# Transposing the normalised tokens of layer 0 by DMA instead of on TensorE

## Chip, cores and metric

One Trainium2 chip, 8 cores; each core computes one batch element of 4096 tokens. The metric is the device time of the slowest core in microseconds (us), the median of the runs.

## The reference, cut to what matters

```python
D_MODEL = 1024; BATCH = 8; SEQ = 4096; DEPTH = 2; CTX_LEN = 256
A_W = 512; B_W = 512              # u, v, g_a, x_b, g_b: 512 columns each
...
for layer in range(DEPTH):
    shift, scale, gate = adaln(c[:, None, :], ada_w[layer], ada_b[layer])
    h = rms_norm(x, norm_g[layer]) * (1.0 + scale) + shift
    if layer % 2 == 0:
        y = mixer_ab(h, w_in_ab[i], v_norm_g[i], spatial_w[i], spatial_b[i], w_out_ab[i])
        ...                        # the same for the context tokens
        x = x + gate * y
    else:
        ...                        # windowed attention with context keys
return rms_norm(x, final_g)

def mixer_ab(h, w_in, v_g, s_w, s_b, w_out):
    z = h @ w_in
    u, v, g_a, x_b, g_b = jnp.split(z, [A_W, 2 * A_W, 3 * A_W, 3 * A_W + B_W], axis=-1)
    v = layer_norm(v, v_g).reshape(bsz, L // CHUNK, CHUNK, A_HEADS, A_HEAD_DIM)
    sv = jnp.einsum('bnphc,hqp->bnqhc', v, s_w) + s_b.T[:, :, None]
    y_a = u * sv.reshape(bsz, L, A_W) * jax.nn.silu(g_a)
    f = jnp.real(jnp.fft.fft2(xb, axes=(1, 3), norm='ortho'))
    y_b = f * jax.nn.silu(g_b)
    return jnp.concatenate([y_a, y_b], axis=-1) @ w_out
```

## The kernel before

Layer 0's sweep walks over 8 groups of 512 tokens (4 tiles of 128 x 1024). A tile is loaded, its mean square is taken on ScalarE, and VectorE scales it into `xn` (bf16, four buffers). TensorE transposes the four tiles of a group into PSUM in four "turns" of two 128-column blocks each, and VectorE reads them, applies the adaLN scale and shift, and writes `hT` (two buffers of 128 x 8 x 512). From `hT` TensorE then computes 20 projections of eight matmuls: xb and v (token-major), gb, ga and u (channel-major), and four small mixes. The list `S1` fixes the order in which every engine's program walks these steps: the turns of group m+1 stand between gb and the ga/u projections of group m (for group 1, behind the last two ga/u pairs of group 0), and the context tokens' work, the adaLN loads and products of layer 1 and the weight staging are strewn between the steps of the groups. The projections rotate through six PSUM banks, the turns through two others.

Of the kernel before, what the change touches and what calls it, by code (L numbers as in the profile page):

```python
# [8 lines left out]
ALU = mybir.AluOpType  # L9
# [171 lines left out]
def build(known):  # L181
    nc = bass.Bass("TRN2", target_bir_lowering=False)
    C = Count(nc, known[0])
    P = Banks(nc, known[1])
# [30 lines left out]
    AB = [M.t("AB%d" % i, [128, 2, 16]) for i in range(2)]  # L215
# [39 lines left out]
    xn = [r.t("xn%d" % i, [128, D], BF16) for i in range(4)]  # L255
# [3 lines left out]
    hT = [r.t("hT%d" % i, [128, 8, 512], BF16) for i in range(2)]  # L259
# [230 lines left out]
    def pe(e):  # L490
# [78 lines left out]
        for w, k in S1:  # L569
            if w == "turn":  # L570
                m, kp = k
                if kp == 0:
                    for j in range(4):
                        e.wait_ge(*C.at("xn", 4 * m + j))
                turn_pair((w,) + k, 4, xn, (2 * kp, 2 * kp + 1), 512)
            elif w == "xb":
                m, j = k // 4, k % 4
                if j == 0:
                    for kp in range(4):
                        e.wait_ge(*P.emptied(("turn", m, kp)))  # L580
                if k == 0:
                    weights(3)
                proj((w, k), hT[m % 2], win, 3, j * 128)
# [4 lines left out]
            elif w in ("gb", "ga", "u"):  # L588
                m, c = k
# [242 lines left out]
    def act(e):  # L832
# [7 lines left out]
        for w, k in S1:  # L840
            if w == "norm":
                e.wait_ge(*C.at("xl", k))
                if k >= 4:
                    e.wait_ge(*C.at("xn", k - 4))
                    e.wait_ge(*P.filled(("turn", k // 4 - 1, 3)))
                e.activation(out=xn[k % 4][:], in_=xt[k % 4][:], func=AF.Square, accum_out=ss[k % 4][:, 0:1]).then_inc(*C.done("sq", k))
            elif w == "xb":
                z, n = P.of((w, k))
                if k >= 3:
                    e.wait_ge(*C.at("stx", k - 3))  # L850
                e.wait_ge(*P.filled((w, k)))
                e.copy(out=xbo[k % 3][:], in_=P.f[z][:]).then_inc(P.free[z], 1)  # L852
                e.wait_ge(*P.emptied((w, k)))
                e.dma_start(out=d_xb.ap()[k * 128:(k + 1) * 128, :], in_=xbo[k % 3][:]).then_inc(*C.landed("stx", k, k % 3))
            elif w == "gb":
                i = 4 * k[0] + k[1]
                if i >= 3:
                    e.wait_ge(*C.at("sts", i - 3))
                silu((w,) + k, sgo[i % 3], 512)
                e.wait_ge(*P.emptied((w,) + k))  # L860
                e.dma_start(out=d_sgb.ap()[:, k[1], k[0] * 512:(k[0] + 1) * 512], in_=sgo[i % 3][:]).then_inc(*C.landed("sts", i, i % 3))
            elif w in ("ga", "cga"):
                i = sga_of[w, k]
                if i >= 2:
                    e.wait_ge(*P.emptied(u_key(i - 2)))
                else:
                    e.wait_ge(*P.filled(("modT", 0)))
                silu((w,) + k if w == "ga" else (w, k), sga[i % 2], 512 if w == "ga" else 256)
            elif w in ("gx", "gc"):
                l, cb = k  # L870
                z, n = P.of((w, l, cb))
                dst = gx1 if l else gx0 if w == "gx" else gc0
                if l:
                    e.wait_ge(*C.at("woutc", 7))
                e.wait_ge(*P.filled((w, l, cb)))
                e.copy(out=dst[:, cb * 512:(cb + 1) * 512], in_=P.f[z][:]).then_inc(P.free[z], 1)
            elif w in ("cnorm", "cfin"):
                l = 0 if w == "cnorm" else 1
                if l:
                    e.wait_ge(*P.emptied(("co", k, 0)))  # L880
                    e.wait_ge(*P.emptied(("co", k, 1)))
                    e.wait_ge(*P.filled(("cturn", 1)))
                else:
                    e.wait_ge(*C.at("cxl", k))
                e.activation(out=xd[k][:], in_=cxt[k][:], func=AF.Square, accum_out=ssc[k][:, 0:1]).then_inc(*C.done("sqc", (l, k)))
            elif w == "cxb":
                z, n = P.of((w, k))
                e.wait_ge(*P.filled((w, k)))
                e.copy(out=xbc[k][:], in_=P.f[z][:]).then_inc(P.free[z], 1)
            elif w == "cgb":  # L890
                silu((w, k), sgbc[k], 256)
            elif w == "dkv":
                z, n = P.of((w, k))
                e.wait_ge(*C.at("kd", k))
                e.copy(out=ap(Vc, k * 260, [[65, 4], [1, 64]]), in_=ap(P.f[z], 256, [[64, 4], [1, 64]])).then_inc(P.free[z], 1)
            elif w == "dkT":
                z, n = P.of((w, k))
                e.wait_ge(*P.filled((w, k)))
                e.copy(out=ap(kcT, k * 128, [[256, 2], [1, 128]]), in_=ap(P.b[z], 0, [[128, 2], [1, 128]])).then_inc(P.free[z], 1)
            elif w == "cz":  # L900
                z, n = P.of((w, k))
                e.wait_ge(*P.filled((w, k)))
                e.copy(out=ZT[k][:], in_=P.f[z][:]).then_inc(P.free[z], 1)
# [75 lines left out]
    def dve(e):  # L979
# [26 lines left out]
        def turned(key, l, xc, dst, ks, nt):  # L1006

            z, n = P.of(key)
            e.wait_ge(*C.at("mods", (l, xc)))
            e.wait_ge(*P.filled(key))  # L1010
            for i, k in enumerate(ks):
                o = e.tensor_scalar(out=dst[:, k, 0:nt], in0=P.b[z][:, i * nt:(i + 1) * nt], scalar1=AB[l][:, xc, k:k + 1],  # L1012
                                    scalar2=AB[l][:, xc, 8 + k:9 + k], op0=ALU.mult, op1=ALU.add)
            o.then_inc(P.free[z], 1)
# [29 lines left out]
        for w, k in S1:  # L1044
# [4 lines left out]
                    norm(7)  # L1049
            elif w == "turn":  # L1050
                m, kp = k
                if m >= 2:
                    e.wait_ge(*P.filled(("u", m - 2, 3)))
                turned((w,) + k, 0, 0, hT[m % 2], (2 * kp, 2 * kp + 1), 512)
            elif w == "v":
                m, j = k // 4, k % 4
                if j == 0 and 0 < m < 7:
# [360 lines left out]
    def sp(e):  # L1418
# [9 lines left out]
        def x_load(t):  # L1428
            e.dma_start(out=xt[t % 4][:], in_=d_x.ap()[t * 128:(t + 1) * 128, :]).then_inc(*C.landed("xl", t, t % 4))
# [23 lines left out]
        for w, k in S1:  # L1453
            if (w, k) == ("gb", (7, 3)):
                for j in range(29, 32):
                    e.wait_ge(*C.at("stx", j))
                e.wait_ge(*P.filled(("turn", 7, 3)))
                e.wait_ge(*P.filled(("u", 6, 3)))
                for jc in range(4):
                    for r2 in range(2):  # L1460
                        e.dma_start(out=ap(XR[jc], 0, [[1, 4096]], 64 * r2, 64),
                                    in_=bass.AP(d_xb, (32 * r2 + 8 * jc) * 512, [[64 * 512, 64], [1, 4096]])).then_inc(*C.landed("xrl", jc, jc))
            if w == "norm" and k < NT - 4:
                if k == 0:
                    e.wait_ge(*C.at("wl", 4))
                e.wait_ge(*C.at("xn", k))
                x_load(k + 4)
            elif w == "mix":
                i = 4 * k[0] + k[1]
                e.wait_ge(*C.at("ym", (w, k)))  # L1470
                e.dma_start(out=d_yT.ap()[:, k[1], k[0] * 512:(k[0] + 1) * 512], in_=ya[i % 3][:]).then_inc(*C.landed("sty", i, i % 3))
            elif w == "cxl":
                e.dma_start(out=cxt[k][:], in_=d_ctx.ap()[k * 128:(k + 1) * 128, :]).then_inc(*C.landed("cxl", k, k))
            elif w == "adal":
                l, cb = k
                s_ = slot_of(l, cb)
                if l == 0:
                    e.wait_ge(*C.at("wl", 2))
                    e.wait_ge(*P.filled(("ada", 0, cb - 4)))
                elif s_ < 14:  # L1480
                    e.wait_ge(*C.at("xnc", (1, 1)))
                else:
                    e.wait_ge(*P.filled(("ada", 1, ADA1[s_ - 14])))
                ada_load(l, cb)
            elif w in ("wol", "wlt"):
                i = k + {"wol": 0, "wlt": 8}[w]
                if 2 <= i < 10:
                    e.wait_ge(*C.at("wsx", i - 2))
                    e.wait_ge(*C.at("woutc", i - 2))
                elif i >= 10:  # L1490
                    e.wait_ge(*C.at("wot", i - 10))
                src = (d_wout0, d_wout1)[("wol", "wlt").index(w)]
                e.dma_start(out=stg[i % 2][:], in_=src.ap()[:, k * 1024:(k + 1) * 1024]).then_inc(*C.landed("wsl", i, i % 2))
                if w == "wlt" and k == 0:
                    e.dma_start(out=Arow1[:], in_=bass.AP(d_ngrow, D, [[0, 128], [1, D]])).then_inc(*C.landed("gbl", 0, 0))
# [122 lines left out]
```

## Time and profile before

| | before |
|---|---|
| time, median of 3 runs | 1250.08 us (1248.7 to 1252.42) |
| span of the profiled execution, slowest core | 1247.4 us (cores 1236.2 to 1247.4) |
| TensorE matmul busy | 1150.7 us, 92% |
| VectorE busy | 768.2 us, 62% |
| ScalarE busy | 621.9 us, 50% |
| GpSimd busy | 422.8 us, 34% |
| chain that ended last, share of TensorE | 84% |
| chain that ended last, share of DMA | 5% |
| granted TensorE clock of the slowest core | 0.980 |

The profiled execution's own time is its span of 1247.4 us, which stands within the spread of the timed runs to 0.1%. The sweep of layer 0 lies between about 60 and 425 us. Within it the turns' matmuls run from 98.9 to 416.7 us. Durations of single matmuls overlap, as they are pipelined; busy time divided by count is what one costs.

### The profile page before, as it was taken

Reading aid. Unit: us, or ns where it says so; the run is one execution under the profiler, and the core shown is the slowest. Engines: PE = TensorE matmul, PEld = TensorE weight load, DVE = VectorE, ACT = ScalarE, POOL = GpSimd, SP = SyncE. Lnnn points to the kernel's source line nnn. Section 1 sums busy time; section 2 is a strip of 40 time slices with the busy share of each in tenths; the row PEclk is TensorE's granted clock in tenths of the full one; section 3 lists DMA queues with packets and bytes.
Section 4 is the critical chain, followed back from the end, with each engine's and each line's share of the span. In section 5 each row is a group of like instructions: output and inputs, shape, how many; then the busy total and the mean of one; then the engine's idle time right before and its main releaser. Section 6 shows DMA issues by size and latency. Waiting matters only on the chain.

```text
span 1247.4 us, 29534 instructions; the slowest of 8 cores (1236.2 to 1247.4 us)
## 1 busy us (share of the span) xinstructions
PE 1150.7 (92%) x9425; PEld 588.5 (47%) x9560; DVE 768.2 (62%) x1445; ACT 621.9 (50%) x828; POOL 422.8 (34%) x512
## 2 busy tenths in 40 slices
PE   2698899997999998799999999999999999999997
PEld 0433354543445447344455454544554545444553
DVE  0324456643554446467777777777777777778775
ACT  1023231322212237147666676676666766766785
POOL 0213245521544220134334334233343342333432
PEclk9998899998998999899999999999999999999999
DMA  9997424447683867500212122121121121112101
GB/s 267 210 198 241 152 76 132 124 139 248 198 253 66 174 163 231 196 23 17 76 55 89 38 71 74 38 82 62 37 90 54 54 73 55 66 61 71 37 19 68
DMA packets 61650, 136.51 MB, mean 109 GB/s; under 512 B 6080, under 2 KB 40384, under 8 KB 55744
## 3 DMA queue, kind: packets, MB, share of 16 engines
q1 hardware_dynamic: 50272, 114.67, 29.3%
q0 software_dynamic: 2016, 11.57, 5.7%
q10 hardware_dynamic: 9216, 8.39, 2.1%
q8 instruction: 84, 1.38, 0.5%
q14 instruction: 62, 0.51, 0.1%
HBM read 112.62 MB, written 33.55 MB: 117 GB/s over the span
## 4 chain that ended last, share of the span: by engine, by line
PE 84%; DMA 5%; issue 4%; DVE 2%; SPq 2%; POOL 2%; ACT 1%; ACTq 0%; POOLq 0%; DVEq 0%
PE p L769 22%; PE p L539 11%; PE p L756 9%; PE p L827 9%; PE p L531 7%; PE p L793 7%; PE p L813 6%; PE p L739 4%; DMA xb_scratch<-s_xbo 2%; DMA s_awst<-ada_w 1%; PE p L506 1%; PE p L552 1%; PE p L515 1%; DMA sgb_scratch<-s_sgo 1%; DMA s_awstl<-ada_w 1%
## 5 line engine op out<-in xcount | busy, mean ns | idle before, releaser
L964 ACT ACTIVATE s_PT<-p 128x1024 bf16<-128x1024 f32 x316 | 310.1, 1025 | 77.2 <-PE p L793 77.1
L769 PE MATMUL p<-s_winc,s_hTl 128*128 128x512 bf16 x1217 | 287.8, 379 | 6.4 <-issue 4.4
L769 PEld LDWEIGHTS p<-s_winc,s_hTl 128*128 128x128 bf16 x1280 | 119.6, 98 | 143.1 <-issue 15.4
L539 PE MATMUL p<-s_hT,s_win 128*128 128x512 bf16 x746 | 177.2, 383 | 4.5 <-ACT s_sgo L836 2.2
L531 PE MATMUL p<-s_win,s_hT 128*128 128x512 bf16 x496 | 122.2, 394 | 9.8 <-DVE s_hT L1012 5.1
L1414 POOL TENSOR_TENSOR s_og<-s_on,s_sgl 128x512 bf16<-128x512 f32 x64 | 102.8, 1607 | 65.4 <-DVE s_on L1274 48.8
L827 PE MATMUL p<-s_wo,s_ogT 128*128 128x512 bf16 x506 | 119.5, 380 | 0.9 <-DVE s_sgl L1239 0.3
L539 PEld LDWEIGHTS p<-s_hT,s_win 128*128 128x128 bf16 x768 | 74.0, 99 | 93.0 <-issue 13.0
L1253 DVE TENSOR_TENSOR s_PT<-s_PT,s_maskb 128x1024 bf16<-128x1024 bf16 x124 | 115.3, 930 | 3.6 <-ACT s_PT L964 3.5
L1403 POOL TENSOR_TENSOR s_qr<-s_ra,s_rb 128x512 bf16<-128x512 f32 x64 | 87.9, 1373 | 84.4 <-DVE s_rb L1232 84.4
L756 PE MATMUL p<-s_wout,s_yTg 128*128 128x512 bf16 x455 | 112.4, 380 | 1.3
L531 PEld LDWEIGHTS p<-s_win,s_hT 128*128 128x128 bf16 x512 | 50.4, 101 | 72.0 <-issue 20.8
L813 PE MATMUL p<-s_Vp,s_PT 128*128 128x65 bf16 x1504 | 84.3, 193 | 0.0
L813 PE MATMUL p<-s_Vc,s_PT 128*128 128x65 bf16 x1024 | 82.8, 194 | 0.2
L1228 DVE TENSOR_TENSOR s_ra<-p,s_ropeT 128x512 f32<-128x512 f32 (+1 forms) x96 | 57.5, 599 | 40.3 <-PE p L769 35.2
L1332 POOL TENSOR_TENSOR s_ya<-s_svt,s_usg 128x512 bf16<-128x512 f32 x32 | 43.1, 1353 | 104.6 <-DVE s_svt L1092 100.0
L813 PEld LDWEIGHTS p<-s_Vp,s_PT 128*128 128x128 bf16 x1504 | 77.7, 97 | 0.0
L1197 DVE TENSOR_TENSOR s_x1t<-p,s_x1t 128x512 f32<-128x512 f32 x64 | 44.1, 689 | 50.9 <-PE p L756 50.8
L827 PEld LDWEIGHTS p<-s_wo,s_ogT 128*128 128x128 bf16 x512 | 46.3, 98 | 59.5 <-issue 13.0
L813 PEld LDWEIGHTS p<-s_Vc,s_PT 128*128 128x128 bf16 x1024 | 66.0, 97 | 15.8 <-issue 14.4
L1003 DVE TENSOR_SCALAR s_xn<-s_xt,s_ss 128x1024 bf16<-128x1024 f32 x32 | 32.6, 1018 | 60.9 <-POOL s_ss L1296 60.9
L852 ACT CAST s_xbo<-p 128x512 bf16<-128x512 f32 x32 | 18.6, 581 | 102.3 <-PE p L531 84.6
(167 smaller groups left out, 1761.4 us busy)
## 6 DMA issues: line engine op xcount, KB each, us to landing
s_xt<-x SPq DMA_DIRECT2D x32, 512.0 KB, 7.5
s_x1t<-x SPq DMA_DIRECT2D x32, 512.0 KB, 3.6
out<-s_x1t SPq DMA_DIRECT2D x32, 512.0 KB, 2.6
s_awst<-ada_w SPq DMA_DIRECT2D x12, 1024.0 KB, 12.3
s_awstl<-ada_w SPq DMA_DIRECT2D x12, 1024.0 KB, 8.6
s_yTg<-yT_scratch SPq DMA_DIRECT2D x15, 512.0 KB, 5.0
s_win<-w_in_ab POOLq DMA_DIRECT2D x5, 1024.0 KB, 18.1
s_winc<-w_in_c POOLq DMA_DIRECT2D x5, 1024.0 KB, 24.2
```

The costliest lines, as they stand in the source:

```text
L531: i = e.matmul(out=P.f[z][:], lhsT=h[:, k, h0:h0 + 128], rhs=w[:, blk, k, :], start=k == 0, stop=k == 7)
L539: i = e.matmul(out=P.f[z][:, 0:nt], lhsT=win[:, blk, k, c * 128:(c + 1) * 128], rhs=h[:, k, :], start=k == 0, stop=k == 7)
L756: i = e.matmul(out=P.f[z][:], lhsT=y_, rhs=wout[:, kk, cb * 512:(cb + 1) * 512], start=kk == 0, stop=kk == 7)
L769: i = e.matmul(out=P.f[z][:], lhsT=hT1[k % 2][:, kk, :], rhs=winc[:, blk, kk, :], start=kk == 0, stop=kk == 7)
L793: i = e.matmul(out=P.f[z][:, half * 512:(half + 1) * 512], lhsT=keys, rhs=qT[k % 3][64 * half:64 * half + 64, 4 * p:4 * p + 4, :], start=T ...
L813: i = e.matmul(out=P.f[z][:, hl * 65:(hl + 1) * 65], lhsT=pt[:, o:o + 128], rhs=vals, start=b == us[0], stop=b == us[-1])
L827: i = e.matmul(out=P.f[z][:], lhsT=ogT[k % 2][:, kk, :], rhs=wo1[:, kk, cb * 512:(cb + 1) * 512], start=kk == 0, stop=kk == 7)
L964: e.activation(out=PT[i % NP][:], in_=ap(P.f[z], 0, [[1, 1024]]), func=AF.Exp, scale=0.125).then_inc(P.free[z], 1)
L1228: e.tensor_tensor(out=ap(t1[r % 2], 0, [[64, nh], [1, 64]]), in0=ap(P.f[z], 0, [[64, nh], [1, 64]]), in1=ap(cs, 0, [[0, nh], [1, 64]]), op ...
L1253: e.tensor_tensor(out=ap(pt, 0, [[128, 8], [1, 128]]), in0=ap(pt, 0, [[128, 8], [1, 128]]), in1=ap(maskb, (b - 2) // 2 * 128, [[0, 8], [1, ...
L1403: e.tensor_tensor(out=o_, in0=ap(t1[r % 2], 0, dims), in1=ap(t2[r % 2], 0, dims), op=ALU.add).then_inc(*C.done("rope", (rk_, k)))
L1414: e.tensor_tensor(out=ap(og[k % 2], p * 256, dims), in0=ap(on_t[p], 0, [[256, 2], [1, 256]]), in1=ap(sg1[k % 3], p * 256, dims), op=ALU.mu ...
```

## The change

Group 0 is transposed as before. For groups 1 to 7 SyncE issues one DMA transpose for each tile, from `xn` straight into `hT`, at the place of the group's first turn; VectorE waits there for all four, and then applies scale and shift in place, in SBUF. `xb` waits for that, and the buffers `xn` come free when their transfer has landed.

```diff
@@ TensorE
             if w == "turn":
                 m, kp = k
+                if m > 0:
+                    continue
...
                 if j == 0:
                     for kp in range(4):
-                        e.wait_ge(*P.emptied(("turn", m, kp)))
+                        e.wait_ge(*(C.at("hTm", (m, kp)) if m else P.emptied(("turn", 0, kp))))
@@ ScalarE, norm
                     e.wait_ge(*C.at("xn", k - 4))
-                    e.wait_ge(*P.filled(("turn", k // 4 - 1, 3)))
+                    e.wait_ge(*(C.at("xnT", k - 4) if k >= 8 else P.filled(("turn", 0, 3))))
@@ VectorE
             elif w == "turn":
                 m, kp = k
-                if m >= 2:
-                    e.wait_ge(*P.filled(("u", m - 2, 3)))
-                turned((w,) + k, 0, 0, hT[m % 2], (2 * kp, 2 * kp + 1), 512)
+                if m == 0:
+                    turned((w,) + k, 0, 0, hT[0], (2 * kp, 2 * kp + 1), 512)
+                    continue
+                if kp == 0:
+                    for j in range(4):
+                        e.wait_ge(*C.at("xnT", 4 * m + j))
+                for kk in (2 * kp, 2 * kp + 1):
+                    o = e.tensor_scalar(out=hT[m % 2][:, kk, :], in0=hT[m % 2][:, kk, :], scalar1=AB[0][:, 0, kk:kk + 1],
+                                        scalar2=AB[0][:, 0, 8 + kk:9 + kk], op0=ALU.mult, op1=ALU.add)
+                o.then_inc(*C.done("hTm", k))
@@ SyncE
             if (w, k) == ("gb", (7, 3)):
...
-                e.wait_ge(*P.filled(("turn", 7, 3)))
+                for j in range(28, 32):
+                    e.wait_ge(*C.at("xnT", j))
...
+            elif w == "turn" and k[0] > 0 and k[1] == 0:
+                m = k[0]
+                if m >= 2:
+                    e.wait_ge(*P.filled(("u", m - 2, 3)))
+                for j in range(4):
+                    e.wait_ge(*C.at("xn", 4 * m + j))
+                    e.dma_start_transpose(out=hT[m % 2][:, :, j * 128:(j + 1) * 128], in_=xn[j][:]
+                                          ).then_inc(*C.landed("xnT", 4 * m + j, j))
```

## Rows read from the trace of the kernel before

**Rows 1.** Groups of instructions, 60 to 480 us: busy us, mean ns | idle before.
```profile
L539 PE MATMUL p<-s_hT,s_win 128*128 128x512 bf16 x746 | 177.2, 383 | 4.5 <-ACT s_sgo L836 2.2 <-ACT s_sga L836 0.8 <-ACT s_xbo L852 0.3
...
L1012 DVE TENSOR_SCALAR s_hT<-p,s_AB 128x512 bf16<-128x512 bf16 x56 | 27.6, 538 | 0.5 <-PE p L552 0.3
...
L552 PE MATMUL p<-s_identB,s_xn 128*128 128x128 bf16 x224 | 16.9, 219 | 1.2 <-DVE s_xn L1003 1.1
L552 PEld LDWEIGHTS p<-s_identB,s_xn 128*128 128x128 bf16 x224 | 14.1, 98 | 5.7 <-issue 3.8
```

**Rows 2.** Timeline, 255 to 257 us: start us, us, engine, line.
```profile
255.45 0.61 PE L552 MATMUL p<-s_identB,s_xn 128*128 128x128 bf16 x8
...
256.61 0.33 SPq L1421 DMA_DIRECT2D s_awstl<-ada_w  x1
```

**Rows 3.** DMA issues, 150 to 420 us: count, KB each, median us to landing.
```profile
s_awstl<-ada_w SPq DMA_DIRECT2D x12, 1024.0 KB, 8.6
s_xt<-x SPq DMA_DIRECT2D x16, 512.0 KB, 6.2
...
yT_scratch<-s_ya SPq DMA_DIRECT2D x22, 128.0 KB, 2.3
```

## The prediction

> TensorE bounds the kernel where the change acts. In the stretch of layer 0's sweep it works through projections of eight matmuls, 1.9 us each, and nearly every other engine waits for it. The change takes 224 transposes out of it, busy 16.9 us [rows 1], and with them 14.1 us of weight loads that mostly overlapped. VectorE keeps the modulation (27.6 us for 56 operations out of PSUM [rows 1]), now from SBUF in bf16, which I expect to be no slower; VectorE isn't the bound.
>
> What is added is four DMA transposes of 256 KB a group. SyncE issues them at the place of the old first turn, and VectorE's program waits for all four before it may modulate, so also before the multiply by u that follows. SyncE is hardly ahead there: in group 3 it issues the adaLN load 1.2 us after TensorE began that turn [rows 2]. I therefore give the transfers no lead, only slack: with VectorE held, TensorE has six banks and can run about five projections, 9 us, before it stops. The first modulated group has a little less room, as its turn stands two projections before its first use.
>
> No row shows a DMA transpose. Plain transfers land in 2.3 us (128 KB) and 6.2 us (512 KB) [rows 3]; if a transpose of 256 KB costs 2 to 3 us in a queue, four land in 8 to 12 us, about the slack. Sum: -17 us of transposes, +3 us of stalls in five groups, +2 us for group 1, and 2 us given back where TensorE waits for the 8.6 us adaLN loads [rows 3], so about -10 us: 1240 us.
>
> The strongest way to the other side: each transpose takes as long as an x tile that is loaded under contention, 6 to 7.5 us, four in a row some 27 us, which beyond 9 us of slack stalls TensorE 18 us in each of six groups, and the kernel takes about 1340 us; half of that excess would still give some 1285 us.
>
> I predict 1240 us, range 1229 to 1285 us; chance of faster by over 0.3% 0.60, within 0.3% 0.10, slower by over 0.3% 0.30.

## The result, and the profile after

The changed kernel takes 1281.74 us (median of 4 runs) against 1251.25 us for the kernel before in the same rounds; the ratio, from undisturbed runs alone, is 1.0251 with a 95% interval of 1.0227 to 1.0275. It is slower by about 31 us, where 10 us less had been forecast.

The page of the changed kernel (its slowest core): span, busy time by engine, the chain that ended last.
```profile
span 1278.3 us, 29045 instructions; the slowest of 8 cores (1266.5 to 1278.3 us)
PE 1146.1 (90%) x9203; PEld 578.7 (45%) x9336; DVE 777.9 (61%) x1445; ACT 621.7 (49%) x828; POOL 422.1 (33%) x512
...
PE 75%; DMA 8%; issue 5%; SPq 4%; DVE 3%; POOL 3%; ACT 1%; ACTq 0%; DVEq 0%; POOLq 0%
```
TensorE's share of the chain fell from 84% to 75%, and its busy time by 4.6 us only, though the 16.9 us of [rows 1] are gone. DMA and the queue of SyncE now hold 12% of the chain, against 7% before. The groups of instructions that answer to [rows 1], 60 to 510 us:
```profile
L539 PE MATMUL p<-s_hT,s_win 128*128 128x512 bf16 x746 | 179.1, 387 | 3.7 <-ACT s_sga L838 1.2 <-issue 0.9 <-DVE s_usg L1090 0.7
L531 PE MATMUL p<-s_win,s_hT 128*128 128x512 bf16 x498 | 123.8, 397 | 21.8 <-DVE s_hT L1061 13.9 <-DVE s_vh L1029 2.7 <-DVE s_yTc L1154 2.4
...
L1061 DVE TENSOR_SCALAR s_hT<-s_hT,s_AB 128x512 bf16<-128x512 bf16 x56 | 35.1, 672 | 50.0 <-DMA s_hT<-s_xn 50.0
```
VectorE stood still for 50.0 us ahead of the modulation (L1061), always for a transpose: 3.9 to 8.6 us in groups 1, 3, 4 and 6, 22.3 us in group 7, and on this core next to nothing in groups 2 and 5, where its program came to the modulation late enough. The chain of waits in the same stretch says how much reached TensorE (us in total, times, longest):
```profile
DVE s_hT L1061 <- DMA s_hT<-s_xn: 50.0, 6, 22.3
...
PE p L605 <- DVE s_usg L1090: 18.2, 3, 14.5
...
PE p L531 <- DVE s_hT L1061: 13.9, 2, 13.4
...
PE p L506 <- DVE s_mod L990: 4.7, 1, 4.7
```
That is 36.8 us of TensorE, in three forms: the mix (L605) waits for a bank that VectorE's product by u (L1090) has not emptied, the next group's first projection (L531) waits for the modulation itself, and an adaLN product (L506) waits for VectorE. In the mix and the adaLN product VectorE's work stands in line behind the transposes. In group 1 that is only part of it: of the 13.4 us ahead of its first projection, 5.9 us lie behind the landing, while VectorE modulates and waits for GpSimd between its products. The kernel before stopped there for 3.2 us, and a kernel without any transposition (below) for 6.3 us.

Two places of the timeline, group 4 and group 7 (start us, us, engine, line):
```profile
268.02 8.48 SPq L1484 DMA_TRANSPOSE s_hT<-s_xn  x4
...
278.50 0.73 DVE L1061 TENSOR_SCALAR s_hT<-s_hT,s_AB 128x512 bf16<-128x512 bf16 x2 [8.61 <-DMA s_hT<-s_xn]
...
279.98 0.38 PE L605 MATMUL p<-s_swT,s_vh 128*128 128x128 bf16 x4 [3.32 <-DVE s_usg L1090]
...
395.26 16.50 SPq L1484 DMA_TRANSPOSE s_hT<-s_xn  x4
...
409.65 0.69 POOL L1369 DMA_DIRECT2D s_winc<-w_in_c  x1 [0.29 <-issue]
...
445.46 0.74 DVE L1061 TENSOR_SCALAR s_hT<-s_hT,s_AB 128x512 bf16<-128x512 bf16 x2 [22.27 <-DMA s_hT<-s_xn]
...
446.94 0.58 PE L605 MATMUL p<-s_swT,s_vh 128*128 128x128 bf16 x4 [14.54 <-DVE s_usg L1090]
```
In group 4 issuing four transposes took 8.5 us of SyncE, and VectorE could go on 10.5 us after the first was issued. In group 7 SyncE issued two transposes at 395.3 and 398.9 us and two more at 408.7 and 410.3 us. GpSimd issued layer 1's input weights (five loads of 1 MB) from 409.65 us on, between the last two. The first three transposes landed after 3.1 to 4.3 us; the last one took 35.1 us and landed at 445.4 us, 0.4 us after the last of the weights. It is the same on all eight cores: one late transpose, 34 to 37 us, 0.3 to 0.4 us behind the weights. The DMA view from 395 to 446 us, by queue and by transfer (count, KB each, median us to landing):
```profile
q0 software_dynamic: 720, 5.24, 57.9%
q1 hardware_dynamic: 4224, 1.05, 14.9%
...
s_winc<-w_in_c POOLq DMA_DIRECT2D x5, 1024.0 KB, 23.5
...
s_hT<-s_xn SPq DMA_TRANSPOSE x4, 3.7
```
The transposes are 1.05 MB in packets of some 250 bytes (4224 packets, so 1056 for one transpose); the weights hold the engines 57.9% of the time. From 417 to 441 us the late transpose (q1), the weights (q0) and ScalarE's stores to a scratch tensor (q10) shared the engines, and each queue got the same number of packets (packets, MB, share):
```profile
q0 software_dynamic: 547, 3.96, 90.9%
q10 hardware_dynamic: 543, 0.51, 6.1%
q1 hardware_dynamic: 547, 0.14, 4.2%
```
A packet of the weights held 7.2 KB and one of the transpose 0.26 KB, so the transpose moved 0.14 MB in 24 us.

The granted TensorE clock around the same stop (windows: PE, PEld, DVE, ACT, POOL busy, clock, DMA share, GB/s):
```profile
415.00:430.00 15.00, 14.89 (x72) 6.94 (x73) 4.28 (x8) 2.99 (x5) 2.35 (x6) 1.00 1.00 177
430.00:447.00 17.00, 2.46 (x13) 0.97 (x11) 1.54 (x4) 0.05 (x1) 0.00 (x0) 0.72 0.86 174
447.00:451.00 4.00, 4.00 (x13) 1.69 (x14) 3.91 (x8) 0.54 (x1) 1.30 (x1) 0.50 0.00 0
447.00:453.00 6.00, 6.00 (x25) 2.68 (x26) 5.91 (x10) 1.14 (x2) 2.42 (x2) 0.64 0.06 22
```
After 14.5 us without work TensorE came back at 0.50 of full speed (1.2 GHz) for the first 4 us, and at 0.64 on average over 6 us (1.2 GHz, then 2.4 GHz), so a stop costs more than its own length.

The time from one group's first xb copy on ScalarE to the next group's, read from the timelines, median over the eight cores, in us; "start of group 7" is the time at which its first copy began, "Fourier" the time from the first matmul of the Fourier stage to the first layer 1 projection:

| | group 0 | 1 | 2 | 3 | 4 | 5 | 6 | start of group 7 | Fourier |
|---|---|---|---|---|---|---|---|---|---|
| before | 49.1 | 58.5 | 53.0 | 48.4 | 52.0 | 43.0 | 51.2 | 419.4 | 59.2 |
| after | 54.4 | 61.8 | 51.1 | 55.7 | 50.0 | 48.0 | 67.3 | 451.5 | 58.1 |
| no transfer | 46.7 | 62.7 | 51.4 | 50.9 | 50.1 | 41.2 | 49.4 | 416.3 | 59.4 |
| weights behind | 55.9 | 62.0 | 51.1 | 55.0 | 50.8 | 47.8 | 49.4 | 434.9 | 62.6 |
| wait late | 52.1 | 63.4 | 52.5 | 49.3 | 55.2 | 42.6 | 65.2 | 445.9 | 57.4 |
| both | 52.8 | 63.5 | 52.6 | 49.2 | 54.0 | 42.5 | 48.5 | 426.2 | 62.2 |
| eighth of the turns | 49.3 | 58.7 | 52.3 | 47.0 | 49.8 | 41.4 | 49.6 | 412.0 | 62.0 |
| both, group 1 on TensorE | 48.5 | 63.1 | 52.5 | 48.8 | 54.7 | 44.0 | 49.4 | 425.6 | 63.4 |

Group m's column also holds the transposition of group m+1, so group 7's transposes stand in column 6. All of the 32 us between before and after arise ahead of group 7's start, 16 of them in column 6; what comes behind is no longer than it was.

What TensorE did between its group 0 and its group 7, from the same eight traces (from the start of group 0's first copy to that of group 7's; median over the cores, us; "idle" is time in which no matmul ran):

| | length | idle | granted clock |
|---|---|---|---|
| before | 354.8 | 24.6 | 0.96 |
| after | 388.1 | 63.5 | 0.92 |
| no transfer | 351.4 | 30.0 | 0.95 |
| both | 361.8 | 42.8 | 0.95 |
| eighth of the turns | 348.0 | 28.0 | 0.96 |

The idle time grew by 38.9 us. The rest of the stretch, in which TensorE worked, shrank by 5.6 us only, although the transposes are out of it: the granted clock was lower.

### The profile page after: what moved, and what is told of

The parts are those of the page before. It is cut to its first block, busy times and chain, and to the rows that moved or that the text cites. A ratio compares the mean times of both kernels' runs of the same rounds, so it can differ in the third digit from the quotient of the medians.

```text
span 1278.3 us, 29045 instructions; the slowest of 8 cores (1266.5 to 1278.3 us)
## 1 busy us (share of the span) xinstructions
PE 1146.1 (90%) x9203; PEld 578.7 (45%) x9336; DVE 777.9 (61%) x1445; ACT 621.7 (49%) x828; POOL 422.1 (33%) x512
## 4 chain that ended last, share of the span: by engine, by line
PE 75%; DMA 8%; issue 5%; SPq 4%; DVE 3%; POOL 3%; ACT 1%; ACTq 0%; DVEq 0%; POOLq 0%
PE p L771 21%; PE p L829 9%; PE p L758 9%; PE p L539 7%; PE p L795 7%; PE p L815 6%; PE p L531 5%; PE p L741 4%; DMA s_hT<-s_xn 4%; DMA xb_scratch<-s_xbo 2%; SPq L1484 2%; DMA s_awst<-ada_w 1%; PE p L506 1%; PE p L515 1%; POOL s_wout L1356 1%
## 5 line engine op out<-in xcount | busy, mean ns | idle before, releaser
L531 PE MATMUL p<-s_win,s_hT 128*128 128x512 bf16 x498 | 123.8, 397 | 21.8 <-DVE s_hT L1061 13.9
L531 PEld LDWEIGHTS p<-s_win,s_hT 128*128 128x128 bf16 x512 | 50.7, 102 | 86.0 <-issue 35.8
L1237 DVE TENSOR_TENSOR s_ra<-p,s_ropeT 128x512 f32<-128x512 f32 (+1 forms) x96 | 57.4, 598 | 39.7 <-PE p L771 34.4
L838 ACT ACTIVATE s_sga<-p 128x512 f32<-128x512 f32 (+1 forms) x36 | 20.5, 572 | 109.7 <-PE p L539 68.4
## 6 DMA issues: line engine op xcount, KB each, us to landing
s_awst<-ada_w SPq DMA_DIRECT2D x12, 1024.0 KB, 12.7
```

Source lines behind the costliest of these rows:

```text
L531: i = e.matmul(out=P.f[z][:], lhsT=h[:, k, h0:h0 + 128], rhs=w[:, blk, k, :], start=k == 0, stop=k == 7)
L1237: e.tensor_tensor(out=ap(t1[r % 2], 0, [[64, nh], [1, 64]]), in0=ap(P.f[z], 0, [[64, nh], [1, 64]]), in1=ap(cs, 0, [[0, nh], [1, 64]]), op ...
```

## Experiments

### No transfer at all

```diff
-                        e.wait_ge(*C.at("xnT", 4 * m + j))
+                        e.wait_ge(*C.at("xn", 4 * m + j))
...
-                    o = e.tensor_scalar(out=hT[m % 2][:, kk, :], in0=hT[m % 2][:, kk, :], scalar1=AB[0][:, 0, kk:kk + 1],
+                    o = e.tensor_scalar(out=hT[m % 2][:, kk, :], in0=xn[kk // 2][:, kk % 2 * 512:kk % 2 * 512 + 512], scalar1=AB[0][:, 0, kk:kk + 1],
...
-                    e.dma_start_transpose(out=hT[m % 2][:, :, j * 128:(j + 1) * 128], in_=xn[j][:]
```

> Left out: the transposition of groups 1 to 7. VectorE modulates the untransposed xn of the group straight into hT, in the same number of operations and of the same shape, bf16 from SBUF, and there is no DMA transpose. It prices the TensorE side alone. Theory 1 (the 16.9 us of transposes on TensorE lay on the path, and the waits for the transfers lost more than that): about 1235 us. Rival (the sweep is paced by VectorE, ScalarE and loads, so that TensorE's freed time is given back anyway): 1246 us or more.

It took 1248.39 us, ratio to before 0.9982 (0.9966 to 0.9998). Theory 1's 1235 us missed, and the rival was right on the price: without the 16.9 us of TensorE transposes, and with nothing in their place, the kernel is only 0.2% faster. The other half of theory 1 stands: from here to the changed kernel lie 33 us, which is what the transfers and the waits for them cost. The table shows where the freed time went. Groups 5 and 6 gain 1.8 us each, less than the 2.4 us of a group's turns; groups 1 and 3 lose 4.2 and 2.5 us. TensorE's idle time between groups 0 and 7 rose by 5.4 us. A timeline of this run, core 0, shows one reason:
```profile
151.74 2.75 DVE L1063 TENSOR_SCALAR s_hT<-s_xn,s_AB 128x512 bf16<-128x512 bf16 x2
151.91 2.43 POOL L1358 TENSOR_TENSOR s_wout<-s_stg,s_gx 128x1024 bf16<-128x1024 f32 x1
...
156.02 3.20 PE L531 MATMUL p<-s_win,s_hTc 128*128 128x512 bf16 x8 [4.08 <-DVE s_hTc L1014]
```
Two modulations out of SBUF need 0.73 us elsewhere; beside a GpSimd product of 2.43 us they take 2.75 us. TensorE waits 4.08 us for what VectorE does next (1.76 us at this place in the kernel before), and then runs eight matmuls in 3.20 us instead of 1.89, at a granted clock of 0.58. The wait ahead of group 1's first projection grew too, from 3.2 to 6.3 us, though its modulations are fast (four in 1.37 us): TensorE comes there earlier, and VectorE, whose products wait for GpSimd, sets the time.

### The weight load of layer 1 behind group 7's transposes

```diff
@@ GpSimd
             elif w == "v":
                 vrstd((w, k), st6[k % 2])
+                if k == 27:
+                    for j in range(28, 32):
+                        e.wait_ge(*C.at("xnT", j))
+                    for blk in (2, 0, 1, 3, 4):
+                        e.dma_start(out=ap(winc, blk * 4096, [[1, 4096]]), in_=d_win1.ap()[:, blk * 4096:(blk + 1) * 4096]
+                                    ).then_inc(*C.landed("wlc", blk, blk))
...
             elif w == "wcl":
                 e.wait_ge(*C.at("wot", 7))
                 e.wait_ge(*P.filled(("ar", 1, 1)))
-                for blk in (2, 0, 1, 3, 4):
-                    e.dma_start(out=ap(winc, blk * 4096, [[1, 4096]]), in_=d_win1.ap()[:, blk * 4096:(blk + 1) * 4096]
-                                ).then_inc(*C.landed("wlc", blk, blk))
```

> Changed kernel, but the five 1 MB loads of layer 1's input weights are issued behind the landing of group 7's four transposes, instead of 2 us after them. Theory 1 (the last two transposes of group 7 landed 35 us after issue because the weight load holds the DMA engines; that is the largest single loss): group 7's VectorE wait falls from 22.3 us to under 8 us and the kernel to about 1265 us. Rival (the transposes are slow by themselves, and the wait in group 7 is theirs): wait and time stay, 1281 us.

It took 1272.54 us, ratio 1.0191 (1.0167 to 1.0214), 9 us less than the changed kernel. Column 6 fell from 67.3 to 49.4 us, exactly the value without any transfer, so the collision with the weights was all of group 7's loss; no wait for its transposes is left on the profiled core. It was one late transpose, not two. Theory 1's 1265 us was still missed by 7.5 us, as half of the gain came back. The weights now leave 12 us behind the group's last transpose instead of 0.6 us ahead of it, and they delay the stores of group 7's x_b: on core 6 the last four landed 9.2 to 19.1 us after their issue, against 1.7 to 2.1 us in the changed kernel. The Fourier stage's input is read back only behind these stores, and TensorE waited for it, although the weights had landed by then (chain of waits, core 6):
```profile
DVE s_hT L1061 <- DMA s_hT<-s_xn: 27.9, 5, 8.9
...
PE p L710 <- DMA s_XR<-xb_scratch: 6.1, 2, 4.8
```
The Fourier stage grew from 58.1 to 62.6 us.

### VectorE waits two ga/u pairs later

```diff
@@ TensorE
-                        e.wait_ge(*(C.at("hTm", (m, kp)) if m else P.emptied(("turn", 0, kp))))
+                        e.wait_ge(*(C.at("hTm", (m, max(kp, 2))) if m else P.emptied(("turn", 0, kp))))
...
@@ VectorE
-                if kp == 0:
+                if kp < 2:
+                    continue
+                if kp == 2:
                     for j in range(4):
                         e.wait_ge(*C.at("xnT", 4 * m + j))
-                for kk in (2 * kp, 2 * kp + 1):
+                for kk in range(4 * kp - 8, 4 * kp - 4):
```

> Changed kernel, but VectorE waits for the four transposes two ga/u pairs later (at the third turn), and modulates four blocks there and four at the fourth turn. Transfers as in the changed kernel. Theory 1 (the loss is VectorE standing in its own program order while u's products wait behind it): waits of 4 to 9 us in groups 3, 4 and 6 vanish, group 7's falls by about 8 us; about 1260 us. Rival (the loss is contention of the transfers with other loads and VectorE's slower in-place operations): within 5 us of 1281 us.

It took 1276.68 us, ratio 1.0220 (1.0198 to 1.0242); the interval overlaps the changed kernel's, so in time it is at most a small gain, as the rival said; theory 1's 1260 us missed. The table is clearer: column 3 fell by 6.4 us and column 5 by 5.4 us, to within 1 us of their values of before, while column 4 rose by 5.2 us. Chain of waits, core 0:
```profile
PE p L531 <- DVE s_hT L1063: 32.4, 5, 16.5
DVE s_hT L1063 <- DMA s_hT<-s_xn: 27.4, 4, 17.7
```
VectorE's waits fell from 50.0 to 27.4 us, of which the last group has 17.7, but TensorE now waits for the modulation at the next group's first projection. Eight modulations bunched before it are slow beside GpSimd (timeline, core 0, the sweep of group 4):
```profile
327.25 2.41 POOL L1363 TENSOR_TENSOR s_wo<-s_stg,s_gx 128x1024 bf16<-128x1024 f32 x1
...
331.64 4.34 DVE L1063 TENSOR_SCALAR s_hT<-s_hT,s_AB 128x512 bf16<-128x512 bf16 x4
333.13 2.38 POOL L1363 TENSOR_TENSOR s_wo<-s_stg,s_gx 128x1024 bf16<-128x1024 f32 x1
...
336.24 3.09 PE L531 MATMUL p<-s_win,s_hT 128*128 128x512 bf16 x8 [2.95 <-DVE s_hT L1063]
```

### Both edits

> Both edits: VectorE waits two ga/u pairs later, and the weight load of layer 1 stands behind group 7's transposes. Theory 1 (the two waits are the whole loss): group 1 still loses 3 to 5 us, the rest is gained, about 1243 us, below the kernel before. Rival (a contention cost of the transfers is left over): 1255 us or more.

It took 1263.88 us, ratio 1.0120 (1.0092 to 1.0149): 18 of the 33 us are recovered by order alone, with the same bytes moved. Against the reordered weight load alone (1272.54 us) the later wait gained 8.7 us, and the two intervals lie apart. The rival's "1255 us or more" holds; that what is left over is contention of the transfers, as it says, is not shown. Of the 15.5 us that are left over the kernel without transfers, 9.9 us arise before group 7's start (426.2 against 416.3; 6.1 of them in column 0), and 2.8 us in the Fourier stage, which waits for its input behind the delayed stores (2.5, 4.0 and 6.7 us of TensorE on three of the cores). TensorE's idle time between groups 0 and 7 is 12.8 us longer than without transfers.

### One transpose in eight, and the modulation out of PSUM

On the kernel before:
```diff
+                    if key[0] == "turn" and key[1] > 0 and (i, j) != (1, 3):
+                        continue
                     o = i * nt + j * 128
```

> Left out: seven of the eight transposes in every turn of groups 1 to 7, on the kernel before; VectorE modulates what stands in PSUM from earlier turns. TensorE loses 196 of 224 transposes (14.8 us busy at 75 ns each), and VectorE's modulation stays as before, out of PSUM at 0.54 us. The kernel without any transfer gained only 1.5 us. Theory 1 (its missing 15 us went into VectorE's modulation out of SBUF, which takes 0.4 us alone but up to 2.4 us beside a GpSimd operation, and holds TensorE up in the groups that carry the context and weight work): about 1237 us. Rival (those groups are paced by loads and by the other engines, so TensorE's freed time is given back however VectorE reads): 1243 us or more.

It took 1246.05 us, ratio 0.9969 (0.9954 to 0.9984). This is the rival's result: TensorE's busy time loses 14.8 us and the kernel 4 to 5 us, though VectorE reads as before. Group 7 starts 7.4 us earlier (412.0), all of it from columns 2 to 6; columns 0 and 1 gain nothing. There TensorE's idle time grew by 1.8 and 0.7 us instead. Three of its waits in the sweep, core 0, in the kernel before and then in this run:
```profile
128.88 1.07 PE L506 MATMUL p<-s_awst,s_scd 128*32 128x256 f32 x16 [0.79 <-DVE s_vh L1027]
...
152.35 0.61 PE L552 MATMUL p<-s_identB,s_xd 128*128 128x128 bf16 x8 [1.76 <-DVE s_hTc L1012]
...
284.77 1.94 PE L506 MATMUL p<-s_awstl,s_scd 128*32 128x256 f32 x16 [5.97 <-DMA s_awstl<-ada_w]
```
```profile
130.42 1.26 PE L506 MATMUL p<-s_awst,s_scd 128*32 128x256 f32 x16 [2.56 <-DVE s_vh L1029]
...
155.13 1.01 PE L554 MATMUL p<-s_identB,s_xd 128*128 128x128 bf16 x8 [2.15 <-DVE s_hTc L1014]
...
284.69 1.94 PE L506 MATMUL p<-s_awstl,s_scd 128*32 128x256 f32 x16 [6.90 <-DMA s_awstl<-ada_w]
```
On core 0 they grow by 1.8, 0.4 and 0.9 us. Only the second, for the modulation of the context tokens, grows on all eight cores; the median over the cores of the first stays at 2.0 us, and that of the waits for the adaLN weights falls from 6.7 to 5.9 us. So which wait takes up the time ahead of group 2 is not shown. The Fourier stage gives back another 2.8 us (62.0 against 59.2). On four of the eight cores TensorE waits there 1.5 to 2.4 us for a VectorE operation that had itself waited 2.0 to 3.2 us for a DMA read of the stored g_b, on one core in the kernel before; the rest is open. Against the run without transfers, which reads SBUF, columns 1 and 3 are 4.0 and 3.9 us shorter and column 0 is 2.6 us longer; the two times' intervals overlap, so the price of reading SBUF beside GpSimd is seen in the sweep but not settled in the total.

### Both edits, and group 1 on TensorE

> The changed kernel with VectorE's wait two ga/u pairs later, the weight load of layer 1 behind group 7's transposes, and group 1 transposed by TensorE and modulated out of PSUM as before. Without the last edit it took 1263.9 us. Theory 1 (group 1's transposes are issued just before their first use, so TensorE waits for them some 5 to 6 us there): about 1258 us. Rival (group 0's longer sweep comes from other things, the weight loads at the start): no change, 1264 us.

```diff
-                if m > 0:
+                if m > 1:
                     continue
```
and the same bound in the other engines' programs. It took 1261.23 us, ratio 1.0100 (1.0082 to 1.0118). Column 0 fell from 52.8 to 48.5 us as theory 1 says, but columns 4 to 6 rose by 0.7, 1.5 and 0.9 us and group 7 starts at 425.6 instead of 426.2. The intervals of the two runs overlap: the loss in group 1 is real in its place, and its worth in the total is not shown.

## Why the prediction was wrong

The sweep of layer 0 walks over eight groups of tokens. A group's "stretch" in what follows is the time from its first x_b copy on ScalarE to the next group's, the median over the cores, and it holds the next group's transposition too.

**Main cause.** VectorE's program stands still at the first modulation of a group until four DMA transposes have landed, 50.0 us in all on the profiled core, and the products by u, the adaLN sums and the modulation itself behind it keep TensorE waiting for 36.8 us. Not all of that is new: 3.2 us of it stood at the same place in the kernel before. With the transposition of groups 1 to 7 left out altogether the kernel took 1248.4 us, with the transposes 1281.7 us: 33 us. TensorE's idle time in the sweep, the median over the cores, was 24.6 us before, 30.0 us with no transposition and 63.5 us with the DMA transposes. The prediction saw this mechanism, and priced it at 3 us for five groups and 2 us for group 1.

**The gain on TensorE (forecast: 17 us, less 2 us given back to loads).** Mis-sized, and the first failing step. The transposes were busy for 16.9 us, but leaving them out with nothing in their place took 1.5 us off the kernel (ratio 0.9982), and leaving out seven in eight, with VectorE unchanged, some 4 to 5 us (0.9969). Part of it is in the reading of the number. In the timeline of the kernel before, the busy time of a turn of eight transposes, 0.61 us from 255.45 us on, overlaps the matmuls on both sides; the next matmul starts 0.45 us after the turn's first:
```profile
255.90 2.32 PE L539 MATMUL p<-s_hT,s_win 128*128 128x512 bf16 x10
```
From start to start a transpose costs 56 ns and not 75 ns, and the 224 took 12.7 to 14.6 us, depending on the core. For the rest the forecast took TensorE's time for path time across the whole sweep. Only in the stretches of groups 3 to 6 does it hold to a degree: with seven in eight left out they lost 1.4 to 2.2 us each, out of the 2.1 us of transposes that each group had lost. In the first two nothing was gained, as TensorE's idle time there grew by 1.8 and 0.7 us. With all of them left out and the modulation read from SBUF, TensorE's waits for the modulation grew from 4.4 to 7.9 us, and those for the modulation of the context tokens from 1.8 to 4.1 us (medians over the cores).

**The duration of the transposes (forecast: 8 to 12 us for four).** Right in four of the seven groups: from the first issue to the last landing it took 7.3 us in group 1, 8.4 us in group 3, 10.4 us in group 4 and 9.3 us in group 6 (profiled core). In groups 2 and 5 it took 15.0 and 14.6 us, and VectorE hardly waited, as it came there late. In group 7 it took 50.1 us.

**The slack (forecast: TensorE can run 9 us while VectorE is held).** Too large in most places, and the second failing step. Counted from the moment at which VectorE stood still, TensorE ran on for 9.2 us in group 7, 6.8 us in group 4 and 4.6 us in group 6; in group 1 it had already stopped. In group 4 that ended in a stop of 3.32 us, and the stretch grew by 7.3 us. What the prediction lacked is what follows a stop. VectorE has the delayed products and the modulations to catch up with, so TensorE goes on only 1.2 to 1.5 us after the landing, in group 1 5.9 us after it. And it returns at a lower granted clock: 0.50 for the first 4 us after the longest stop, and in two of the trial kernels eight matmuls took 3.1 to 3.2 us instead of 1.89 after a stop of 3 to 4 us (clock 0.58). With VectorE's wait moved two ga/u pairs later, the stretches of groups 3 and 5 fell by 6.4 and 5.4 us, and that of group 4 rose by 5.2 us. Alone this took 1276.7 us, within the noise of the changed kernel; on top of the weight load issued later it took the kernel from 1272.5 to 1263.9 us. So the place of the wait is a real part of the loss, but moving it is no cure by itself.

**The collision in group 7 (not forecast).** The third failing step, and the longest single stop. The prediction's slow case assumed slow transfers in each group, and here it was a single transfer that held TensorE longest. The group's last transpose was issued 0.6 us behind the first of five 1 MB loads of layer 1's weights. It landed after 35.1 us, just behind the last of them, where the three before it had taken 3.1 to 4.3 us; VectorE waited 22.3 us and TensorE 14.5 us. With the weight load issued behind the transposes and nothing else changed, the stretch that holds them fell from 67.3 to 49.4 us and the kernel from 1281.7 to 1272.5 us; the Fourier stage took back 4.5 us, and TensorE waited there 3.9 to 6.3 us for its input, as the weights now delayed the stores that it is read from. The trace of the kernel before already showed these loads on their way during group 7's turns (DMA issues, 150 to 420 us):
```profile
s_winc<-w_in_c POOLq DMA_DIRECT2D x5, 1024.0 KB, 24.2
```
The Trainium skill, page "DMA: Bandwidth & Descriptors", section "Queues, rings and completion order", says that each DMA engine takes turns between its queues packet by packet. The trace agrees: from 417 to 441 us the weights' queue and the transpose's queue got 547 packets each, of 7.2 KB and of 0.26 KB. One transpose is 1056 such small packets and the whole load is 720, so packet by packet the load is through first.

**The first group (forecast: +2 us).** Group 0's stretch, which holds group 1's transposition, grew by 5.3 us, with a stop of TensorE of 13.4 us, where the kernel before had 3.2 us and the one without transposition 6.3 us. With group 1 back on TensorE, in the kernel with both reorderings, the stretch fell by 4.3 us; in the kernel's time that gain is not shown (1261.2 against 1263.9 us, intervals overlap).

**VectorE's modulation (forecast: no slower).** Wrong. Out of PSUM it took 534 to 545 ns in each of 64 operations. Out of SBUF, in the changed kernel (ns, least, median, most), it took:
```profile
L1061 DVE TENSOR_SCALAR s_hT<-s_hT,s_AB x56: 400/408/2440, 109.3 to 452.0; 128x512 bf16<-128x512 bf16 x56
```
Its 56 operations took 35.1 us, not 27.6. The long ones lie beside GpSimd products of 2.4 us. The Trainium skill, page "SBUF — State Buffer", section "Who interferes with whom", says that a VectorE operation in a two-port mode and GpSimd exclude each other for a whole instruction; the trace agrees, 0.4 us alone against 2.44 us at most. What it costs in the kernel's time is not settled.

So the likeliest case of 1240 us missed by 42 us. By an estimate from these runs, 10 to 13 us of it is the gain that was not there (15 us forecast, 1.5 to 5 us measured), 9 us net is the collision, and the rest is stops that were longer and dearer than the slack allowed for.

## What to carry to other kernels

Busy time of the bounding engine is path time only where that engine has no gaps, and the busy time of short, overlapping matmuls counts their overlap too; before an operation is moved off it, leave the operation out on trial, which here showed 1.5 us where 17 us had been counted. A transfer that replaces work on an engine needs a lead, not only a duration: issue it early, place the wait for it as late as the in-order programs allow, with no other engine's work queued behind it, and look at which bulk load shares its stretch. Moving the bulk load pays in full only if the next stage has time to spare for it; here half of its gain came back as a loss in the stage behind.

## What the runs showed of the hardware that was not expected

- A DMA transpose of 128 x 1024 bf16 from SBUF to SBUF takes 1.2 to 1.3 us of SyncE's queue to issue at best and 4.84 us at most, and lands after 3.1 us at best, 4.4 us in the median and 35.1 us at most (28 of them, on the slowest core). In the window 103.5 to 107.5 us, in which only transposes ran, 0.76 MB moved, 191 GB/s in the mean and 274 GB/s in the best slice. The Trainium skill, page "Advanced Engine Details and Errata", section "DMA Advanced Topics", expects 350 to 400 GB/s; the window here stays below that, and the measurement decides.
- Queues that share the DMA engines got the same number of packets, whatever their size: 547, 547 and 543 in 24 us, of 7.2, 0.26 and 0.94 KB. A transpose of 256 KB in 1056 small packets, issued just behind the start of a 5 MB load in 720 packets, landed 0.4 us after the load's end.
- A VectorE `tensor_scalar` in bf16 is faster out of SBUF (0.40 us) than out of PSUM (0.54 us), and up to six times slower beside GpSimd (2.44 us), while out of PSUM it stayed between 534 and 545 ns in all 64 operations.
- TensorE's granted clock after 14.5 us of idleness was 0.50 over the next 4 us and averaged 0.64 over the next 6 us.
